# A first block of 128 tokens summed by fetches instead of 64, and dense products with V over 384 columns instead of 448

## The chip, the cores and the metric

One core of a Trainium2 chip runs the kernel; the other cores are idle. The time is device microseconds of one execution on that core, and the median of three executions is what counts. Lower is better. TensorE is called PE here, its weight loads PEld, VectorE DVE, ScalarE ACT, GpSimd POOL and SyncE SP.

## What is computed

Two decoder layers over 512 tokens of width 1024: three parallel token mixers, cross attention to 256 memory tokens, and PEER, a retrieval over 16384 single-neuron experts. The change lies in the last part of PEER. Cut to what matters, after each of 8 heads has chosen its 16 experts for a token (`idx`, with softmax weights `gates`):

```python
def block(args):
    hh, ii, gg = args
    u = u_tab[ii]
    act = jax.nn.gelu(jnp.einsum('bthkd,btd->bthk', u, hh).astype(F32)) * gg
    vv = v_tab[ii]
    return jnp.einsum('bthk,bthkd->btd', act.astype(h.dtype), vv)
```

So each token's output is a weighted sum of 8 x 16 = 128 rows of V, each of 1024 float32 numbers.

## The kernel before

**The expert stage** (`experts_stage`, line 1655) runs once in each of the two layers. It has two halves.

The first half computes all dot products with U. For each of 128 blocks of 128 experts (`n`), SP loads a 512 KB tile of U, ACT rounds it to float32r (`uh`, line 1914), DVE makes the remainder (`ul`, line 1989), PE does 24 products of 512 columns (line 1848), ACT applies GELU, and SP stores the block of 128 x 512 numbers (`gelu_of_dots`). Between these steps DVE and POOL choose each token's experts, and PE turns the choice into a dense table of weights, 16 tokens at a time (`products`, line 1859: 32 small products; results copied out by ACT and stored by SP in `gates_by_token`).

The second half computes the sums with V in two ways that share the tokens between them.

- **Dense, for the tokens from `FEW` on.** It is done in 128 steps, one for each block of 128 rows of V. In a step, SP loads `v` (line 1773) and, every fourth step, the stored GELU values and weights of four blocks (`act` and `gate`, lines 1767 and 1768). DVE multiplies act by gate (line 2098). ACT rounds V (`vh`, line 1945) and the product (`ah`, line 1947), DVE makes the remainders `vl` (line 2100) and `al` (line 2102), and PE does 24 products (line 1882), three for each of eight banks, with as many columns as there are dense tokens: 448. The tiles of V and their parts come in pairs: ACT can round block n only when PE has finished block n-2, and SP can load block n only when DVE has used block n-2.
- **By fetching, for the first `FEW` = 64 tokens.** Each has 128 chosen rows. The tokens lie on partitions 0 to 63 with the first 64 of their rows, and again on partitions 64 to 127 with the other 64. For each slot c, POOL issues two indirect DMAs (lines 1835 and 1836): 128 single numbers of `gelu_of_dots`, and 128 rows of V, 4 KB each. DVE then *joins* the slot (`join`, line 2055): a tiny product (line 2060) and a pass over 1024 columns that adds the scaled rows to `acc` (line 2066). There are three buffers for rows, and POOL fetches slot c only after join c-3. There are 64 joins, put behind step 10 + 7c/4.

**What sets the order.** Each engine runs its instructions in the order in which the code writes them. On DVE, `joins` puts join c behind a step's three operations. In the first layer's second half DVE also carries `TableWork` for the next layer (`advance`, between steps 6 and 108, most of it between steps 24 and 68), and SP stores its 7.6 MB of tables at steps 104, 109, 114 and 119. At the end the upper 64 partitions of `acc` are sent down by a DMA (`other`), both halves are added to X, and the dense sums are copied out, transposed in 32 blocks and added to X in 8 pieces.

Of the kernel before, what the change touches and what calls it, by code (L numbers as in the profile page):

```python
# [21 lines left out]
P = 128  # L22
D = 1024
T = 512
L = 2
TB = T // P
# [9 lines left out]
SLOTS = PH * TOPK  # L36
GCH = 64
GSCALE = 4096.0
FEW = 64
GE = 4  # L40
RING = 3
LEVELS = [64, 32, 16, 8, 4, 2, 1]
# [1 line left out]
F32 = mybir.dt.float32  # L44
# [3 lines left out]
U32 = mybir.dt.uint32  # L48
ALU = mybir.AluOpType
# [1605 lines left out]
def experts_stage(nc, m, io, l, h_hi, h_lo, val, idx, sc, few, u, below, picks, gates_dram, dots_dram, psum):  # L1655
# [5 lines left out]
    HT = 32  # L1661
    T0 = FEW
    N = T - T0
    NBT, NH = N // BT, N // HT
    HS = SLOTS // 2
    NG = 3
    JOIN0 = 10
    KEY0, CH0, LIST0, HOT0, V0 = 2, 7, 17, 45, 122
    hkk = [P, PH, TOPK, TOPK]
    wide = [P, G, P, Q]  # L1670
    with ExitStack() as ctx, stage(nc, "u_hi", "u_lo", "dot_mm", "gelu_done", "dots_out0", "dots_out1",
# [1 line left out]
                                   "listed", "turned", "list_copied", "gate_lo", "ids_made", "hot_i", "hot_j", "weighed", "gate_mm", "gate_copied",  # L1673
                                   "gate_out0", "gate_out1", "v_in0", "v_in1", "g_in0", "g_in1", "d_in0", "d_in1", "v_hi", "v_lo", "gated",
                                   "act_hi", "act_lo", "y_mm", "bank_done", "x_added",
                                   "picked", "spread", "weighed_few", "joined", "few_in", "folded", "y_copied", "y_copied_v", "y_turned", *TableWork.SEMS) as s:
        sb = lambda n, sh, dt=F32: ctx.enter_context(buffer(nc, n, sh, dt))
        lower = lambda n, sh, dt=F32: below.enter_context(buffer(nc, n, sh, dt))
        uh = [lower(f"uh{i}", [P, KD, P], F32R) for i in range(RING)]
# [2 lines left out]
        with ExitStack() as early:  # L1682
            def kept(ctx):
                tmp = lambda n, sh, dt=F32: ctx.enter_context(buffer(nc, n, sh, dt))
                return tmp, lambda n, sh, dt=F32: [tmp(f"{n}{i}", sh, dt) for i in range(2)]

            tmp, _ = kept(early)
            lists = tmp("lists", [P, 4, T], F16)
            flat = tmp("flat", [P, SLOTS])
            own = tmp("own", [P, P])  # L1690
            ids_b = tmp("ids_b", [P, 2, HS], U32)
            w_b = tmp("w_b", [P, HS])
            iota = tmp("iota", [P, P])
            ids = tmp("ids", [P, P, Q], F16)
            with ExitStack() as choosing:
                tmp, two = kept(choosing)
                rest = tmp("rest", [P, 4, 256])
                cand = two("cand", [P, PH, TOPK * TOPK])
                pos = tmp("pos", [P, PH, TOPK], U32)
                idxf = two("idxf", [P, PH, 2, TOPK], F16)  # L1700
                best = two("best", [P, PH, TOPK])
                ab_i = tmp("ab_i", [P, 2, SLOTS], U32)
                ab = tmp("ab", [P, 2, SLOTS], F16)
                hot = [two(f"hot{i}", hkk, F16) for i in range(2)]
                numbers = tmp("numbers", [P, TOPK])
                which = tmp("which", [P, TOPK, TOPK], F16)
                top, den = tmp("top", [P, PH]), tmp("den", [P, PH])
                out3 = two("out3", [P, 3, SLOTS])
            tmp, two = kept(early)
            hot_j = two("hot_j", wide, F16)  # L1710
            hot_i = tmp("hot_i", wide, F16)
            part = two("part", [P, 2, G, P, Q], F16)
            held = two("held", [P, P, HT])
# [3 lines left out]
        scratch = [sb(f"half{i}", [P, G5 // 2, J5, C5]) for i in range(2)]  # L1717
        rows = [sb(f"rows{i}", [P, D]) for i in range(NG)]
        acc = sb("acc", [P, D])
        other = sb("other", [P, D])  # L1720
        ys = [x[:].rearrange("p a b c -> p (a b c)").rearrange("p (k t) -> p k t", k=4) for x in scratch]
        vv = [sb(f"v{i}", [P, D]) for i in range(2)]
        vh = [sb(f"vh{i}", [P, D], F32R) for i in range(2)]
# [10 lines left out]
        row0 = l * PK  # L1734
        pick, pick_w, pick_d, token = picks
# [2 lines left out]
        rows_here = lambda c: 32 * (l * len(range(c % NG, HS, NG)) + c // NG + 1)  # L1738
        joins = {}
        for c in range(HS):  # L1740
            joins.setdefault(JOIN0 + c * 7 // 4, []).append(c)
        fw = lambda t: t[:].rearrange("p k e -> p (k e)")
        dot_bank = lambda n: psum[:, n % 2, :]
        list_bank = lambda tb: psum[:, 6 + tb % 2, :]
        with nc.Block() as block:
            @block.sync
            def _(sp):
# [27 lines left out]
                for n in range(PK):  # L1775
                    if 1 <= n and n + 2 < PK:
                        load_u(n + 2)
                    if n:
                        store_dots(n - 1)
                    c, r = divmod(n - HOT0 - 8, 4)  # L1780
                    if 0 <= c < NH and r == 0:
                        store_gates(c)
                    if n == CH0 + 17:
                        sp.wait_ge(s["picked"], 1)
                        sp.dma_start(pick[FEW:], ids_b[0:FEW]).then_inc(s["spread"], 16)
                        sp.dma_start(pick_w[FEW:], w_b[0:FEW]).then_inc(s["spread"], 16)
                    if n == V0:
                        for c in range(2):
                            sp.wait_ge(gate_out[c], 16 * (NH // 2))
                            sp.wait_ge(dots_out[c], 16 * (V0 // 2 - 1))  # L1790
                        load_v(0)
                        load_v(1)
# [6 lines left out]
                for n in range(2, PK):  # L1799
                    load_v(n)  # L1800
                    if work is not None and n in (104, 109, 114, 119):
                        work.store(sp, (n - 104) // 5)
                sp.wait_ge(s["joined"], HS)
                sp.dma_start(other[0:FEW], acc[FEW:]).then_inc(s["folded"], 16)
                if work is not None:
                    work.stored(sp)

# [1 line left out]
            def _(pool):  # L1809
# [14 lines left out]
                    if tb + 2 < TB:  # L1824
                        sums(tb + 2)

                pool.wait_ge(s["spread"], 32)
                pool.wait_ge(s["dot_mm"], PK)
                for c in range(2):
                    pool.wait_ge(gate_out[c], 16 * (NH // 2))  # L1830
# [8 lines left out]
            def _(pe):  # L1839
# [59 lines left out]
                for half in range(2):  # L1899
                    pe.wait_ge(s["y_copied"], 2 * half + 2)  # L1900
                    pe.wait_ge(s["y_copied_v"], 2 * half + 2)
                    for b in range(TB):
                        for k in range(4):
                            mm = nc.tensor.transpose(psum[:, 4 * half + b, k * P:(k + 1) * P], ys[half][:, k, b * P:(b + 1) * P], m.ident[:])
                        mm.then_inc(s["y_turned"], 1)
# [77 lines left out]
            def _(v):  # L1983
                st = Steps(v, s["dve_step"])
# [57 lines left out]
                def pick_few():  # L2042

                    o3 = out3[0]
                    st.link(v.scalar_tensor_tensor(flat[0:FEW, :], o3[0:FEW, 0, :], float(P), o3[0:FEW, 1, :], ALU.mult, ALU.add))
                    for to, half in ((pick, 0), (ids_b, 1)):
                        from_ = flat[0:FEW, half * HS:(half + 1) * HS]
                        st.then(v.tensor_scalar(to[0:FEW, 0, :], from_, float(row0 * P), None, ALU.add))
                        st.then(v.tensor_scalar(to[0:FEW, 1, :], from_, float(T), token[0:FEW, :], ALU.mult, ALU.add))
                    st.then(v.tensor_copy(pick_w[0:FEW, :], o3[0:FEW, 2, 0:HS]))  # L2050
                    st.then(v.tensor_copy(w_b[0:FEW, :], o3[0:FEW, 2, HS:]))
                    st.settle()
                    v.engine_nop().then_inc(s["picked"], 1)

                def join(c):
                    if c == 0:
                        v.wait_ge(s["spread"], 32)
                    v.wait_ge(m.rows_picked[c % NG], rows_here(c))
                    d = pick_d[:, c:c + 1]
                    v.tensor_tensor(d, d, pick_w[:, c:c + 1], ALU.mult).then_inc(s["weighed_few"], 1)  # L2060
                    v.wait_ge(s["weighed_few"], c + 1)
                    if c == 0:
                        v.tensor_scalar(acc[:], rows[0][:], pick_d[:, 0:1], None, ALU.mult).then_inc(s["joined"], 1)
                    else:
                        v.wait_ge(s["joined"], c)
                        v.scalar_tensor_tensor(acc[:], rows[c % NG][:], pick_d[:, c:c + 1], acc[:], ALU.mult, ALU.add).then_inc(s["joined"], 1)
# [78 lines left out]
                for n in range(2, PK):  # L2145
# [8 lines left out]
                            work.last(v)  # L2154
                    for c in joins.get(n, ()):
                        join(c)
                for half in range(2):
                    v.memset(ys[half][:, :, 0:T0], 0.0).then_inc(s["few_in"], 1)
                v.wait_ge(s["joined"], HS)
                v.wait_ge(s["folded"], 16)  # L2160
                for x in (acc, other):
                    v.tensor_tensor(m.X[0:FEW, 0, :], m.X[0:FEW, 0, :], x[0:FEW], ALU.add).then_inc(s["few_in"], 1)
                    v.wait_ge(s["few_in"], 3 if x is acc else 4)
                for k in range(1, KD, 2):
                    v.wait_ge(s["bank_done"], k + 1)
                    v.tensor_copy(ys[k // 4][:, k % 4, T0:], psum[:, k, 0:N]).then_inc(s["y_copied_v"], 1)
                for half in range(2):
                    for b in range(TB):
                        v.wait_ge(s["y_turned"], TB * half + b + 1)
                        x = m.X[:, b, half * W:(half + 1) * W]  # L2170
                        v.tensor_tensor(x, psum[:, 4 * half + b, :], x, ALU.add).then_inc(s["x_added"], 1)

# [233 lines left out]
def expert_layer(nc, m, io, l, sm, psum):  # L2406

    c = COL["norm_ffn"][0]
    with ExitStack() as base, ExitStack() as below:
        picks = [base.enter_context(buffer(nc, n, [P, *sh], dt)) for n, sh, dt in  # L2410
                 (("pick", [2, SLOTS // 2], U32), ("pick_w", [SLOTS // 2], F32), ("pick_d", [SLOTS // 2], F32), ("token", [1], F32))]
        h = below.enter_context(hi_lo(nc, "h", [P, KD, T]))
        u = [below.enter_context(buffer(nc, f"u{i}", [P, D], F32)) for i in range(RING)]
        val = below.enter_context(buffer(nc, "val", [P, TB, 2 * PH, TOPK], F32))
# [120 lines left out]
```

## Time and profile before

| | us |
|---|---|
| median of 3 runs | 5094.56 |
| lowest, highest | 5085.47, 5105.86 |
| the profiled execution | 5116.41 |
| its span, first to last instruction | 5114.7 |
| mean granted TensorE clock, as a share of 2.4 GHz | 0.961 |

The profiled execution is 22 us (0.4%) above the median, and 1.7 us of it lie outside the span. The two second halves of the expert stage take from 1994.2 to 2653.6 us (first layer) and from 4454.3 to 5093.1 us (second layer) of the span. A row of the profile's groups gives a line, an engine, an operation and its operands, the busy time, the mean of one, and then the idle time of the engine before them with what ended it. Matmul records overlap: each is as long as its latency, so the pace of PE is read from the distance between starts.

### The profile page before, as it was taken

What the parts mean: (1) busy time and instruction counts of PE and PEld (TensorE: products, weight loads), DVE (VectorE), ACT (ScalarE), POOL (GpSimd) and SP (SyncE); (2) the same over time, 40 slices, a digit from 0 to 9 for tenths busy, and PEclk for the clock granted to TensorE, in tenths of its full rate; (3) what the DMA queues carried; (4) which work ended last, traced back from release to release, by engine and by line L of the source; (5) the groups of instructions that cost most, each with busy time, mean ns of one, the idle gap of its engine ahead of it and who ended that gap; (6) DMA issues with size and microseconds to landing.
All of it is one profiled execution on the core that took longest, in us unless ns stands there. A gap on an engine that the chain in (4) does not pass through costs nothing. (4 is left out here: it accounts for less than half of the span.)

```text
span 5114.7 us, 57498 instructions
## 1 busy us (share of the span) xinstructions
PE 4700.7 (92%) x23144; PEld 3955.0 (77%) x23144; DVE 2729.9 (53%) x4469; ACT 1747.2 (34%) x2141; POOL 478.7 (9%) x332
## 2 busy tenths in 40 slices
PE   5799689889999999999989977887999999999998
PEld 4577667667888888988978765675788888889997
DVE  6422544337975533787652145443698554256665
ACT  3322332323335543333332232322333555223333
POOL 0000210000300000222200011000021000012220
PEclk9899888989999999999999988999999999999999
DMA  4323023212446555777852211320244566578785
GB/s 174 154 83 131 22 78 134 95 58 71 143 142 206 205 197 193 259 248 252 286 192 99 99 70 68 116 107 32 79 146 143 190 206 209 176 238 264 253 265 188
DMA packets 339048, 801.64 MB, mean 157 GB/s; under 512 B 25441, under 2 KB 202465, under 8 KB 319841
## 3 DMA queue, kind: packets, MB, share of 16 engines
q1 hardware_dynamic: 316256, 730.79, 42.3%
q0 software_dynamic: 22528, 67.19, 3.9%
q8 instruction: 184, 3.01, 0.2%
q14 instruction: 80, 0.65, 0.0%
HBM read 633.17 MB, written 159.91 MB: 155 GB/s over the span
## 5 line engine op out<-in xcount | busy, mean ns | idle before, releaser
L1882 PE MATMUL psum<-al,vh 128*128 128x448 f32 x2048 | 757.2, 370 | 22.9 <-DVE al L2102 22.6
L1882 PE MATMUL psum<-ah,vl 128*128 128x448 f32 x2048 | 755.3, 369 | 0.0
L1882 PE MATMUL psum<-ah,vh 128*128 128x448 f32 x2048 | 755.1, 369 | 0.0
L1989 DVE TENSOR_TENSOR ul<-u,uh 128x1024 fp32r<-128x1024 f32 x256 | 364.5, 1425 | 613.1 <-ACT uh L1914 610.9
L306 DVE TENSOR_TENSOR w_lo<-w,w_hi 128x1024 fp32r<-128x1024 f32 x200 | 244.3, 1225 | 743.2 <-ACT w_hi L301 741.8
L1945 ACT CAST vh<-v 128x1024 fp32r<-128x1024 f32 x256 | 269.1, 1051 | 852.7 <-PE psum L1882 642.8
L2100 DVE TENSOR_TENSOR vl<-v,vh 128x1024 fp32r<-128x1024 f32 x256 | 313.8, 1226 | 419.7 <-ACT vh L1945 392.5
L1848 PE MATMUL psum<-h_lo,uh 128*128 128x512 f32 x2048 | 517.4, 395 | 13.8 <-DVE ul L1989 13.8
L1848 PE MATMUL psum<-h_hi,ul 128*128 128x512 f32 x2048 | 507.5, 390 | 0.0
L1848 PE MATMUL psum<-h_hi,uh 128*128 128x512 f32 x2048 | 505.8, 389 | 0.0
L1848 PEld LDWEIGHTS psum<-h_lo,uh 128*128 128x128 f32 x2048 | 380.9, 189 | 93.0 <-DVE ul L1989 16.3
L1848 PEld LDWEIGHTS psum<-h_hi,ul 128*128 128x128 f32 x2048 | 385.4, 188 | 81.5
L1848 PEld LDWEIGHTS psum<-h_hi,uh 128*128 128x128 f32 x2048 | 384.4, 188 | 79.9
L1882 PEld LDWEIGHTS psum<-al,vh 128*128 128x128 f32 x2048 | 386.8, 189 | 66.0 <-DVE vl L2100 26.9
L1882 PEld LDWEIGHTS psum<-ah,vh 128*128 128x128 f32 x2048 | 386.7, 189 | 37.0
L1882 PEld LDWEIGHTS psum<-ah,vl 128*128 128x128 f32 x2048 | 386.9, 189 | 36.8
L1920 ACT ACTIVATE ge<-psum 128x512 f32<-128x512 f32 x256 | 153.2, 598 | 746.1 <-PE psum L1848 745.9
L1835 POOL DMA_INDIRECT pick_d<-gelu_of_dots,pick x128 | 137.6, 1075 | 1939.9 <-DMA gelu_of_dots<-ge 1092.3
L1914 ACT CAST uh<-u 128x1024 fp32r<-128x1024 f32 x256 | 266.2, 1041 | 96.0 <-DMA u<-in_peer_u 94.7
L301 ACT CAST w_hi<-w 128x1024 fp32r<-128x1024 f32 x200 | 209.7, 1052 | 185.2 <-PE psum L289 171.3
L280 PE MATMUL psum<-hT_lo,w_hi 128*128 128x512 f32 x960 | 248.5, 400 | 14.8 <-DVE w_lo L306 10.6
L280 PE MATMUL psum<-hT_hi,w_lo 128*128 128x512 f32 x960 | 241.3, 393 | 0.0
(436 smaller groups left out, 6754.2 us busy)
## 6 DMA issues: line engine op xcount, KB each, us to landing
u<-in_peer_u SPq DMA_DIRECT2D x256, 512.0 KB, 3.8
v<-in_peer_v SPq DMA_DIRECT2D x256, 512.0 KB
gelu_of_dots<-ge SPq DMA_DIRECT2D x256, 256.0 KB, 2.1
gates_by_token<-held SPq DMA_DIRECT2D x28, 2048.0 KB, 7.5
act<-gelu_of_dots SPq DMA_DIRECT2D x64, 896.0 KB
gate<-gates_by_token SPq DMA_DIRECT2D x64, 896.0 KB
w<-in_w_fm SPq DMA_DIRECT2D x12, 2048.0 KB, 7.9
w<-in_w_gate SPq DMA_DIRECT2D x12, 2048.0 KB, 7.9
```

The costliest lines, as they stand in the source:

```text
L280: mm = matmul(self.ps[:, q, 0:self.N], w[:, k, :], a[:, k, 0:self.N], start=(x == 0 and k == 0), stop=(x == 2 and k == KD - 1))
L301: a.copy(self.shaped(self.hi[q % 2]), self.unit_of(p, q)).then_inc(self.s["hi_done"], 1)
L306: v.tensor_tensor(self.shaped(self.lo[q % 2]), self.unit_of(p, q), self.shaped(self.hi[q % 2]).bitcast(F32), ALU.subtract).then_inc(self.s ...
L1835: pool.indirect_dma_start(pick_d[:, c:c + 1], None, every_dot, bass.IndirectOffsetOnAxis(ap=pick[:, 1, c:c + 1], axis=0)).then_inc(m.rows_ ...
L1848: mm = nc.tensor.matmul(dot_bank(n), w[r][:, k, :], h[:, k, :], start=(x == 0 and k == 0), stop=(x == 2 and k == KD - 1))
L1882: mm = nc.tensor.matmul(psum[:, k, 0:N], w[p][:, k * P:(k + 1) * P], q[p][:], start=(n == 0 and x == 0), stop=(n == PK - 1 and x == 2))
L1914: a.copy(fw(uh[r]), u[r][:]).then_inc(s["u_hi"], 1)
L1920: a.activation(ge[n % 2][:], dot_bank(n), ACT.Gelu_apprx_tanh).then_inc(s["gelu_done"], 1)
L1945: a.copy(vh[p][:], vv[p][:]).then_inc(s["v_hi"], 1)
L1989: v.tensor_tensor(fw(ul[r]), u[r][:], fw(uh[r]).bitcast(F32), ALU.subtract).then_inc(s["u_lo"], 1)
L2100: v.tensor_tensor(vl[p][:], vv[p][:], vh[p][:].bitcast(F32), ALU.subtract).then_inc(s["v_lo"], 1)
```

## The change

`FEW` is 128. The whole first block of 128 tokens, one a partition, is summed by fetching, and the dense products have 384 columns. Each of the 128 partitions goes through all 128 slots of its token, so there are 128 fetches of 128 rows and 128 joins in each layer instead of 64. The joins begin behind step 6 and follow each other at 15/16 of a step. The second copy of the choice (`ids_b`, `w_b`), its DMAs and the fold of `acc` (`other`) are gone, and 24 sets of weight products are made instead of 28. At the end 24 blocks are transposed instead of 32, and 6 pieces are added instead of 8.

```diff
-FEW = 64
+FEW = P
@@ experts_stage @@
-    HS = SLOTS // 2
+    HS = SLOTS
     NG = 3
-    JOIN0 = 10
+    JOIN0 = 6
...
-            joins.setdefault(JOIN0 + c * 7 // 4, []).append(c)
+            joins.setdefault(JOIN0 + c * 15 // 16, []).append(c)
@@ SP @@
-                    if n == CH0 + 17:
-                        sp.wait_ge(s["picked"], 1)
-                        sp.dma_start(pick[FEW:], ids_b[0:FEW]).then_inc(s["spread"], 16)
-                        sp.dma_start(pick_w[FEW:], w_b[0:FEW]).then_inc(s["spread"], 16)
...
-                sp.wait_ge(s["joined"], HS)
-                sp.dma_start(other[0:FEW], acc[FEW:]).then_inc(s["folded"], 16)
@@ POOL @@
-                pool.wait_ge(s["spread"], 32)
+                pool.wait_ge(s["picked"], 1)
@@ PE, at the end @@
-                    for b in range(TB):
+                    for b in range(1, TB):
@@ DVE, at the end @@
-                for half in range(2):
-                    v.memset(ys[half][:, :, 0:T0], 0.0).then_inc(s["few_in"], 1)
                 v.wait_ge(s["joined"], HS)
-                v.wait_ge(s["folded"], 16)
-                for x in (acc, other):
-                    v.tensor_tensor(m.X[0:FEW, 0, :], m.X[0:FEW, 0, :], x[0:FEW], ALU.add).then_inc(s["few_in"], 1)
-                    v.wait_ge(s["few_in"], 3 if x is acc else 4)
+                v.tensor_tensor(m.X[:, 0, :], m.X[:, 0, :], acc[:], ALU.add).then_inc(s["few_in"], 1)
```

What stands in a row on DVE, in the middle of the second layer's second half, where it has no other work. A step is the product of `act` and `gate`, then `vl`, then `al`; `acc` marks a join. Before:

```order
L2060 TENSOR_TENSOR pick_d<-pick_d,pick_w 128x1
L2066 SCALAR_TENSOR_TENSOR acc<-rows_419,pick_d,acc 128x1024
L2098 TENSOR_TENSOR act_434<-act_434,gate_436 128x448
L2100 TENSOR_TENSOR vl_427<-v_423,vh_425 128x1024
L2102 TENSOR_TENSOR al_431<-act_434,ah_429 128x448
L2098 TENSOR_TENSOR act_434<-act_434,gate_436 128x448
L2100 TENSOR_TENSOR vl_428<-v_424,vh_426 128x1024
L2102 TENSOR_TENSOR al_432<-act_434,ah_430 128x448
```

Now:

```order
L2046 TENSOR_TENSOR pick_d<-pick_d,pick_w 128x1
L2052 SCALAR_TENSOR_TENSOR acc<-rows_415,pick_d,acc 128x1024
L2084 TENSOR_TENSOR act_427<-act_427,gate_429 128x384
L2086 TENSOR_TENSOR vl_421<-v_417,vh_419 128x1024
L2088 TENSOR_TENSOR al_425<-act_427,ah_423 128x384
L2046 TENSOR_TENSOR pick_d<-pick_d,pick_w 128x1
L2052 SCALAR_TENSOR_TENSOR acc<-rows_413,pick_d,acc 128x1024
```

A join stood behind four steps of seven; now one stands behind every step, and once in fifteen steps two.

The same engine in the first layer, where the tables of the next layer are made (lines 897, 898 and 900 are passes over 2048 columns). Before:

```order
L897 TENSOR_TENSOR pc_tail<-bc,pr 128x16x128
L898 TENSOR_TENSOR half_215<-bc,pi 128x2048
L2098 TENSOR_TENSOR act_232<-act_232,gate_234 128x448
L2100 TENSOR_TENSOR vl_225<-v_221,vh_223 128x1024
L2102 TENSOR_TENSOR al_229<-act_232,ah_227 128x448
L900 TENSOR_TENSOR pc_tail<-pc_tail,half_215 128x16x128
```

Now:

```order
L897 TENSOR_TENSOR pc_tail<-bc,pr 128x16x128
L898 TENSOR_TENSOR half_213<-bc,pi 128x2048
L2046 TENSOR_TENSOR pick_d<-pick_d,pick_w 128x1
L2052 SCALAR_TENSOR_TENSOR acc<-rows_216,pick_d,acc 128x1024
L2084 TENSOR_TENSOR act_229<-act_229,gate_231 128x384
L2086 TENSOR_TENSOR vl_222<-v_218,vh_220 128x1024
L2088 TENSOR_TENSOR al_226<-act_229,ah_224 128x384
L900 TENSOR_TENSOR pc_tail<-pc_tail,half_213 128x16x128
```

The table passes stand where they stood, by steps, and the added joins stand between them and the next step's operations.

## Rows read from the trace of the kernel before

**Rows 1.** The page: two groups, one of PE and one of POOL.

```profile
L1882 PE MATMUL psum<-al,vh 128*128 128x448 f32 x2048 | 757.2, 370 | 22.9 <-DVE al L2102 22.6
...
L1835 POOL DMA_INDIRECT pick_d<-gelu_of_dots,pick x128 | 137.6, 1075 | 1939.9 <-DMA gelu_of_dots<-ge 1092.3
```

**Rows 2.** PE's timeline: start, length, instructions; 448, 512 and 256 columns.

```profile
4599.67 0.37 PE L1882 MATMUL psum<-ah,vl 128*128 128x448 f32 x1
...
4604.63 0.37 PE L1882 MATMUL psum<-ah,vl 128*128 128x448 f32 x1
...
4402.56 1.98 PE L1848 MATMUL psum<-h_hi,uh 128*128 128x512 f32 x8
4404.37 1.98 PE L1848 MATMUL psum<-h_lo,uh 128*128 128x512 f32 x8
...
107.31 1.12 PE L2313 MATMUL psum<-memT_hi,w_lo 128*128 128x256 f32 x8
...
108.27 1.12 PE L2313 MATMUL psum<-memT_hi,w_hi 128*128 128x256 f32 x8
```

**Rows 3.** Busy time, granted clock, DMA share and GB/s by stretch, second halves.

```profile
core 0: us, PE busy (x) PEld busy (x) DVE busy (x) ACT busy (x) POOL busy (x), PEclk, DMA share, GB/s
4520.00:5040.00 520.00, 519.63 (x2516) 471.64 (x2515) 323.67 (x435) 157.83 (x209) 123.39 (x118) 1.00 0.79 258
...
2123.95:2351.75 227.80, 220.01 (x1058) 199.67 (x1057) 197.20 (x279) 69.15 (x89) 58.60 (x50) 0.99 0.78 250
2351.75:2527.65 175.90, 175.19 (x856) 160.16 (x855) 110.38 (x149) 57.85 (x74) 42.76 (x42) 1.00 0.82 266
2527.65:2614.78 87.13, 79.42 (x377) 71.57 (x376) 50.22 (x68) 24.37 (x32) 11.97 (x12) 0.97 0.87 298
2614.78:2653.57 38.79, 38.79 (x183) 35.16 (x183) 18.56 (x26) 10.90 (x16) 0.00 (x0) 0.97 0.42 122
...
2510.00:2560.00 50.00, 50.00 (x243) 45.41 (x243) 31.98 (x42) 14.71 (x20) 12.36 (x14) 1.00 0.96 336
```

**Rows 4.** DVE's timeline, second layer: idle time before it in brackets.

```profile
4609.48 1.23 DVE L2100 TENSOR_TENSOR vl<-v,vh 128x1024 fp32r<-128x1024 f32 x1 [2.66 <-ACT vh L1945]
4610.62 0.62 DVE L2102 TENSOR_TENSOR al<-act,ah 128x448 fp32r<-128x448 f32 x1
4611.16 0.15 DVE L2060 TENSOR_TENSOR pick_d<-pick_d,pick_w 128x1 f32<-128x1 f32 x1
4611.35 1.29 DVE L2066 SCALAR_TENSOR_TENSOR acc<-rows,pick_d,acc 128x1024 f32<-128x1024 f32 x1
4612.55 0.62 DVE L2098 TENSOR_TENSOR act<-act,gate 128x448 f32<-128x448 f32 x1
```

**Rows 5.** DMA issues of the page: KB each, median us to landing where shown.

```profile
u<-in_peer_u SPq DMA_DIRECT2D x256, 512.0 KB, 3.8
v<-in_peer_v SPq DMA_DIRECT2D x256, 512.0 KB
...
gate<-gates_by_token SPq DMA_DIRECT2D x64, 896.0 KB
```

**Rows 6.** Who waited for whom from 4520 to 5050 us: total, times, longest.

```profile
ACT vh L1945 <- DMA v<-in_peer_v: 69.5, 16, 5.5
```

**Rows 7.** DVE's groups from 2123.95 to 2351.75 us, the first layer's steps with tables.

```profile
L2100 DVE TENSOR_TENSOR vl<-v,vh 128x1024 fp32r<-128x1024 f32 x44 | 53.9, 1224 | 25.3 <-ACT vh L1945 22.8 <-issue 2.4
L2066 DVE SCALAR_TENSOR_TENSOR acc<-rows,pick_d,acc 128x1024 f32<-128x1024 f32 x26 | 33.4, 1285 | 0.9
```

**Rows 8.** PE's timeline in the first half: one set of weight products.

```profile
1702.00 2.02 PE L1869 MATMUL psum<-part,hot_j 128*128 128x128 f16 x32
1703.82 2.09 PE L1848 MATMUL psum<-h_lo,uh 128*128 128x512 f32 x8
```

**Rows 9.** PE's and DVE's timeline at the end of the first layer's stage.

```profile
2653.78 3.66 PE L1904 MATMUL psum<-ident,half 128*128 128x128 f32 x32
2654.52 4.86 DVE L2171 TENSOR_TENSOR X<-psum,X 128x512 f32<-128x512 f32 x8
```

More of the change, by code:

```diff
@@ L1675, in experts_stage @@
                                    "act_hi", "act_lo", "y_mm", "bank_done", "x_added",
-                                   "picked", "spread", "weighed_few", "joined", "few_in", "folded", "y_copied", "y_copied_v", "y_turned", *TableWork.SEMS) as s:
+                                   "picked", "weighed_few", "joined", "few_in", "y_copied", "y_copied_v", "y_turned", *TableWork.SEMS) as s:
         sb = lambda n, sh, dt=F32: ctx.enter_context(buffer(nc, n, sh, dt))
@@ L1690, in experts_stage @@
             own = tmp("own", [P, P])
-            ids_b = tmp("ids_b", [P, 2, HS], U32)
-            w_b = tmp("w_b", [P, HS])
             iota = tmp("iota", [P, P])
@@ L1719, in experts_stage @@
         acc = sb("acc", [P, D])
-        other = sb("other", [P, D])
         ys = [x[:].rearrange("p a b c -> p (a b c)").rearrange("p (k t) -> p k t", k=4) for x in scratch]
@@ L2045, in pick_few @@
                     st.link(v.scalar_tensor_tensor(flat[0:FEW, :], o3[0:FEW, 0, :], float(P), o3[0:FEW, 1, :], ALU.mult, ALU.add))
[L2046 to L2051, printed above, removed]
+                    st.then(v.tensor_scalar(pick[:, 0, :], flat[:], float(row0 * P), None, ALU.add))
+                    st.then(v.tensor_scalar(pick[:, 1, :], flat[:], float(T), token[:], ALU.mult, ALU.add))
+                    st.then(v.tensor_copy(pick_w[:], o3[:, 2, :]))
                     st.settle()
@@ L2055, in join @@
                 def join(c):
-                    if c == 0:
-                        v.wait_ge(s["spread"], 32)
                     v.wait_ge(m.rows_picked[c % NG], rows_here(c))
@@ L2167, in _ @@
                 for half in range(2):
-                    for b in range(TB):
-                        v.wait_ge(s["y_turned"], TB * half + b + 1)
+                    for b in range(1, TB):
+                        v.wait_ge(s["y_turned"], (TB - 1) * half + b)
                         x = m.X[:, b, half * W:(half + 1) * W]
@@ L2410, in expert_layer @@
         picks = [base.enter_context(buffer(nc, n, [P, *sh], dt)) for n, sh, dt in
-                 (("pick", [2, SLOTS // 2], U32), ("pick_w", [SLOTS // 2], F32), ("pick_d", [SLOTS // 2], F32), ("token", [1], F32))]
+                 (("pick", [2, SLOTS], U32), ("pick_w", [SLOTS], F32), ("pick_d", [SLOTS], F32), ("token", [1], F32))]
         h = below.enter_context(hi_lo(nc, "h", [P, KD, T]))
```

## The prediction

> **What bounds the kernel now.** I read the page's groups first [rows 1]: the products of line 1882 are the largest group (three groups of 2048, 6144 products over both layers), and PE sat idle only 22.9 us before them. So the second halves are set by PE wherever nothing else is late. Next its timeline [rows 2], for the pace: the same product of two neighbouring steps starts 4.96 us apart, 24 products later, so one of 448 columns takes 206.7 ns. Next the table of stretches [rows 3]: in the second layer, from 4520 to 5040 us, PE is busy 519.6 of 520 us at a granted clock of 1.00 (the level of 2.4 GHz); DVE has 62%, but the DMA engines have 79% of their time and move 258 GB/s. That is the resource nearest to PE. In the first layer's steps 24 to 68, where DVE also makes tables, DVE is busy 197.2 of 227.8 us, and a step takes 227.8/44 = 5.18 us, not 4.96: there DVE already sets the pace at times.
>
> The DMA rate checks against the sizes [rows 5]. A step loads 512 KB of V, a quarter of two loads of 896 KB (act is as large as gate), and 4/7 of a fetch of 512 KB: 1253 KB or 1.28 MB in 4.96 us, 259 GB/s.
>
> **Part by part.**
>
> *PE in the second halves.* By the same rows [rows 2] a product of 512 columns takes 1.81/8 = 226 ns and one of 256 columns 0.96/8 = 120 ns, each with its own weights. That excludes a floor from weight loads near 207 ns. The slope is 0.415 ns a column. For 384 columns the line through those two gives 173 ns, and the slope taken from 448 columns gives 180 ns. A step of 24 then needs 4.15 to 4.32 us on PE. PE alone would gain 0.64 to 0.81 us in each step.
>
> The Trainium skill, "TensorE: Matmul & The Clock Gate", section "Back-to-back issue gap", gives an isolated gap of N/2.4 + 2.5 ns; that would be 189 ns at 448 columns, where the row shows 206.7, and 162.5 ns or 3.9 us a step at 384. The row decides, and nothing below uses it.
>
> *DMA.* A step now loads 512 KB of V, a quarter of 2 x 768 KB, and 16/15 of a fetch: 512 + 384 + 546 = 1442 KB, 1.48 MB. Per token the fetches move more than the dense way saved. Two stretches [rows 3] bound the rate. From 2510 to 2560 us 336 GB/s were moved and PE was never idle: 1.48/0.336 = 4.40 us a step. From 2527.65 to 2614.78, where the tables are stored in large pieces, 298 GB/s were moved while PE lost 7.7 us: 1.48/0.298 = 4.96 us. I take 4.6 us (321 GB/s): nearer to the first, since there are no stores in most steps; above it, since act and gate still come as one lump every fourth step. V of the step behind that lump is late even now: ACT waited for V 16 times between 4520 and 5050 us, for 69.5 us in all [rows 6], hidden by about 2 us of slack in a step. A shorter PE step takes 0.7 us of that slack away.
>
> *DVE.* By the starts [rows 4]: `vl` 1.14 us, `al` 0.54, a join 1.39 (11.16 to 12.55), and the product with the gates as long as `al`. The two short ones shrink by 64/448 to 0.46. A step needs 1.14 + 2 x 0.46 + 16/15 x 1.39 = 3.5 us. In the second layer that fits in 4.6 us, and the join lies where DVE idled before `vl` (2.66 us in that row). In the first layer's 44 steps with tables it doesn't: 47 joins instead of 26 [rows 7] add 21 x 1.39 = 29 us to 197.2, the 88 short operations give back 7, so 219 us of work. The idle time left there is 30.6 us, 25.3 of it waiting for `vh`, which a late DVE no longer does. With 5 to 10 us of it left the stretch takes 224 to 229 us, against 227.8. I count it at nothing, with -4 and +10 as its ends. The gain on PE is lost there whole: the added joins cover it.
>
> *POOL.* Two issues of about 1.08 us for each slot [rows 1], every 4.3 us or more: not a bound. Its wait for join c-3 stays; behind the wait only later fetches are queued. The removed DMAs and waits on SP and the fold were not on the path; I count them at nothing.
>
> *First halves.* Four sets of weight products fewer in each layer, on PE, which is never idle there. One takes 1.82 us [rows 8]: 8 x 1.82 = 15 us. Their masks on DVE, copies on ACT and stores go as well, beside PE's work.
>
> *Ends.* Eight transposes and two of eight additions fewer. The additions set the end, 4.86/8 = 0.6 us each [rows 9]: 2 x 1.2 = 2 us.
>
> **The sum**, at 4.6 us a step where DMA sets it:
> - second layer, 128 steps: 128 x 0.36 = -46
> - first layer, steps 0 to 23: 24 x 0.36 = -9
> - steps 24 to 67: 0
> - steps 68 to 103: 175.9 [rows 3] to 36 x 4.6 = 166: -10
> - the last 24 steps, 87.1 + 38.8 = 125.9 us now. The first sixteen must also store 7.6 MB: 16 x 1.48 + 7.6 = 31.2 MB, at 317 GB/s (midway between the two rates) 98.5 us; eight more at 4.6 are 37: 135 us, +9. This part gets longer, since the DMA engines no longer have room for the stores.
> - first halves -15, ends -2
>
> Together -73 us: the profiled execution would go from 5116.4 to 5043. It stood 22 us above the median; the change is taken off the median: 5094.6 - 73 = 5022 us.
>
> **The rivals.**
>
> *PE keeps the bound* (4.32 us a step). For it: the 50 us at 336 GB/s without an idle moment, and 1.48 MB in 4.32 us are only 342 GB/s. Against it: V comes late already at 258 GB/s. It gives -82 for the second layer, -15, -3, -20 and +2 for the parts of the first (31.2 MB at 336 GB/s, then eight steps), and -17: 5094.6 - 135 = 4959 us. The Trainium skill, "DMA: Bandwidth & Descriptors", section "Where 436 GB/s comes from", names about 358 GB/s as the limit of HBM for a core; by it a step's 1.48 MB would take 4.1 us, less than PE's, which is this case. No stretch [rows 3] shows more than 336.
>
> *DMA takes all of it back* (298 GB/s, 4.96 us a step). For it: the stretch with the stores is the only one in which the demand was above what was delivered for long, and 128 scattered rows are added every step. It gives 0 for the second layer, 0, +8, +3 and +18 for the first, and -17: 5107 us, no change that can be measured.
>
> *The fetches come too late: slower.* Place: DVE's wait in `join` for the rows of slot c. Behind it on DVE stand the next step's three operations, and PE waits for those. Now POOL has three joins' lead, 3 x 7/4 = 5.25 steps or 26 us; then it has 2.8 steps, 13 us at 4.6. A round takes the two issues (2.15 us), the landing, and the join (1.44): with a landing of L us behind the issue a step can't be shorter than (3.6 + L)/2.81. It decides from L = 9.4 us (4.6 us a step), and makes the kernel measurably slower from about 10.5. At L = 12 a step takes 5.55 us: +75 for the second layer, +40 for the first's steps without tables, +18 and +18 for those with tables and stores, -17: 5229 us. The trace doesn't show L. A load of 512 KB lands in 3.8 us in the first half [rows 5]; three times that under a full load would do it.
>
> The Trainium skill, in the same page's section "Anatomy of one DMA — SWDGE (gpsimd) path", fits 2.0 us plus bytes/436e3 for a DMA that GpSimd issues, 3.2 us for 512 KB. That speaks against this rival; no row here shows it.
>
> **How the numbers follow.** Forecast (steps of 4.45 to 4.8 us, 4993 to 5061) 0.52; PE's bound 0.20; DMA takes it back 0.16; late fetches 0.12. About 0.5% (25 us) is what a measurement of this kernel can tell from no change. Faster by more: 0.52 + 0.20 = 0.72. Within it: 0.16. Slower: 0.12. The range of 8 in 10 leaves out the late fetches and little of the rest: from 4950, below PE's bound by the pace of 173 ns in part of the steps, to 5100, nearly all of the third case. The forecast's own range is 4990 to 5065.
>
> **What would show it.** PE's starts: 24 products of 384 columns in 4.15 to 4.32 us when nothing is late. In the second layer's second half: DMA share over 0.9, 310 to 340 GB/s, PE idle 5 to 8% of the time, and its releaser `vl` or `al` behind `vh` behind V's DMA, once in four steps. In the first layer, steps 24 to 67: DVE over 95% busy, 224 to 238 us. The last 24 steps there: longer than 126 us. In the first halves 48 sets of products, 15 us less. I am wrong if DVE waits before line 2046 for rows (late fetches), if PE is never idle in the second layer (its bound), or if its pace at 384 columns is above 190 ns.

## The result and the profile after

| | before | changed |
|---|---|---|
| median of 19 runs each, us | 5097.2 | 5107.75 |
| lowest to highest | 5085.5 to 5119.9 | 5100.0 to 5118.8 |
| ratio, with its 95% interval | | 1.0022 (1.0012 to 1.0031) |
| the profiled execution's span, us | 5114.7 | 5116.3 |
| mean granted clock | 0.961 | 0.947 |

Nothing was gained: 0.2% slower, where 1.4% faster was forecast. The spans of the two profiled executions differ by 1.6 us, so they can be compared part by part. The one of the kernel before lies 19 us above its median and the changed kernel's 10 us above, so 9 us of the 10.6 between the medians can't be placed in these traces.

The page of the changed kernel, its busy times and the groups that answer to [rows 1], with ACT's rounding of V beside them (busy time, mean ns, then idle time before and what ended it):

```profile
PE 4559.5 (89%) x22872; PEld 3908.2 (76%) x22872; DVE 2821.4 (55%) x4677; ACT 1706.1 (33%) x2133; POOL 801.7 (16%) x588
...
L1873 PE MATMUL psum<-al,vh 128*128 128x384 f32 x2048 | 717.1, 350 | 169.1 <-DVE al L2088 168.9
...
L1873 PEld LDWEIGHTS psum<-al,vh 128*128 128x128 f32 x2048 | 402.9, 197 | 195.7 <-DVE vl L2086 190.9
...
L1936 ACT CAST vh<-v 128x1024 fp32r<-128x1024 f32 x256 | 268.8, 1050 | 726.5 <-DMA v<-in_peer_v 390.6
```

PE's idle time before the dense products rose from 22.9 to 169.1 us, and V's DMA now ends the largest part of ACT's idle time before the rounding of V. The trace gives 208.0 us of that wait, 44 times, for the kernel before, and 390.6 us, 98 times, for this one.

The stretches of the changed kernel that answer to [rows 3]: length, busy time of PE, PEld, DVE, ACT and POOL with their counts, granted clock, DMA share, GB/s. The first two are the whole second halves of the two layers.

```profile
1987.60:2659.40 671.80, 574.25 (x3073) 558.23 (x3072) 514.25 (x756) 198.72 (x266) 300.92 (x256) 0.94 0.84 285
4455.40:5095.70 640.30, 568.75 (x3072) 558.24 (x3072) 447.61 (x637) 190.40 (x257) 293.99 (x256) 0.95 0.85 285
...
4520.00:5040.00 520.00, 460.97 (x2489) 451.92 (x2488) 372.38 (x533) 154.21 (x207) 253.32 (x221) 0.95 0.88 295
```

The same two halves of the kernel before:

```profile
1994.50:2653.60 659.10, 639.69 (x3073) 580.84 (x3072) 448.52 (x631) 203.13 (x266) 138.54 (x128) 0.99 0.77 252
4454.30:5093.10 638.80, 635.31 (x3073) 577.44 (x3072) 381.21 (x512) 193.33 (x257) 133.32 (x128) 1.00 0.76 247
```

So the second layer's half went from 638.8 to 640.3 us (4.99 and 5.00 us a step), the first layer's from 659.1 to 671.8. PE's own pace did fall as it should. Its timeline, three of 25 products in a row:

```profile
4620.09 0.33 PE L1873 MATMUL psum<-al,vh 128*128 128x384 f32 x1
4620.26 0.33 PE L1873 MATMUL psum<-ah,vl 128*128 128x384 f32 x1
...
4624.25 0.33 PE L1873 MATMUL psum<-al,vh 128*128 128x384 f32 x1
```

From 4620.09 to 4624.25 lie 24 products: 4.16 us a step, 173 ns a product. Of the 640.3 us of the second layer's half, 128 x 4.16 = 532 are this work and 71.5 are PE idle, in 36 stalls. Of the remaining 36, about 30 are the price of the lower clock: 15 of the 36 stalls are followed by 9 to 18 products that start further apart than 0.173 us, most of them 0.32. The mean clock agrees: 0.95 over 640 us is 64 us at 1.2 GHz instead of 2.4, which loses half of them, 32. The rest lies around the stalls themselves, where the products don't overlap.

**One stall, read through.** SP's, ACT's and PE's timelines of the changed kernel, 4700 to 4722 us; idle time before an instruction stands in brackets.

```profile
4700.81 0.33 SPq L1770 DMA_DIRECT2D v<-in_peer_v  x1
4701.18 0.43 SPq L1764 DMA_DIRECT2D act<-gelu_of_dots  x1
4701.66 0.51 SPq L1765 DMA_DIRECT2D gate<-gates_by_token  x1
4704.72 16.25 SPq L1770 DMA_DIRECT2D v<-in_peer_v  x4
```

```profile
4714.85 1.04 ACT L1936 CAST vh<-v 128x1024 fp32r<-128x1024 f32 x1 [6.84 <-DMA v<-in_peer_v]
4715.80 0.51 ACT L1938 CAST ah<-act 128x384 fp32r<-128x384 f32 x1
4716.87 1.05 ACT L1936 CAST vh<-v 128x1024 fp32r<-128x1024 f32 x1 [0.56 <-DMA v<-in_peer_v]
```

```profile
4717.77 0.41 PE L1873 MATMUL psum<-al,vh 128*128 128x384 f32 x1 [2.99 <-DVE al L2088]
...
4720.04 0.52 PE L1873 MATMUL psum<-ah,vh 128*128 128x384 f32 x1
4720.36 0.52 PE L1873 MATMUL psum<-al,vh 128*128 128x384 f32 x1
```

Act and gate are issued at 4701.2 and 4701.7, 1.5 MB together. The next load of V goes behind them at 4704.7. ACT waits 6.84 us for V, DVE makes the remainders, and PE starts again at 4717.77 after 2.99 us of idling. Then its products start 0.32 us apart instead of 0.173: from 4718.4 to 4721.6 us the granted clock was 0.50, the level of 1.2 GHz. The DMA engines from 4705 to 4720 us, and then the stretch at half clock:

```profile
4705.00:4715.00 10.00, 9.78 (x57) 9.45 (x55) 6.99 (x11) 1.61 (x3) 5.93 (x6) 1.00 1.05 370
4715.00:4720.00 5.00, 2.23 (x8) 2.26 (x9) 4.04 (x6) 2.84 (x4) 1.69 (x3) 0.83 0.86 298
4718.40:4721.60 3.20, 3.20 (x11) 3.20 (x11) 3.17 (x6) 0.51 (x1) 2.01 (x2) 0.50 0.60 231
```

They are full for 10 us and then are not. Over the half they are busy 85% of the time. My reading, which the experiments test: that is no limit of the rate but a queue with too little asked for in advance.

V is not the only thing that is late. In this stall DVE first waited for fetched rows, and only then for ACT's rounding of V:

```profile
4712.22 0.20 DVE L2046 TENSOR_TENSOR pick_d<-pick_d,pick_w 128x1 f32<-128x1 f32 x1 [1.51 <-DMA rows<-in_peer_v,pick]
...
4715.93 1.23 DVE L2086 TENSOR_TENSOR vl<-v,vh 128x1024 fp32r<-128x1024 f32 x1 [1.72 <-ACT vh L1936]
```

With V in time, `vl` could have started at most 1.72 us earlier, so that part of the 2.99 us is V's and the rest is not. In most of the larger stalls DVE waits for `gate`, which stands in the queue just before V, and then 1.5 to 2.9 us more for V. In four short stalls, 4.5 us of PE's idle time together, rows were late and V was not. The waits of the second layer's half, from 4455 to 5096 us (in all, times, longest):

```profile
ACT vh L1936 <- DMA v<-in_peer_v: 199.1, 49, 8.5
PE psum L1873 <- DVE al L2088: 71.5, 36, 4.6
DVE act L2084 <- DMA gate<-gates_by_token: 42.4, 22, 5.1
DVE pick_d L2046 <- DMA rows<-in_peer_v,pick: 24.2, 15, 3.4
```

### The profile page after: what moved, and what is told of

Its sections match the earlier page's. It is cut to its first block and busy times, and to the rows that moved or that the text cites. A ratio compares the mean times of both kernels' runs of the same rounds, so it can differ in the third digit from the quotient of the medians.

```text
span 5116.3 us, 57523 instructions
## 1 busy us (share of the span) xinstructions
PE 4559.5 (89%) x22872; PEld 3908.2 (76%) x22872; DVE 2821.4 (55%) x4677; ACT 1706.1 (33%) x2133; POOL 801.7 (16%) x588
## 5 line engine op out<-in xcount | busy, mean ns | idle before, releaser
L1873 PE MATMUL psum<-al,vh 128*128 128x384 f32 x2048 | 717.1, 350 | 169.1 <-DVE al L2088 168.9
L1873 PE MATMUL psum<-ah,vl 128*128 128x384 f32 x2048 | 708.2, 346 | 0.0
L1873 PE MATMUL psum<-ah,vh 128*128 128x384 f32 x2048 | 706.8, 345 | 0.0
L1873 PEld LDWEIGHTS psum<-al,vh 128*128 128x128 f32 x2048 | 402.9, 197 | 195.7 <-DVE vl L2086 190.9
L1826 POOL DMA_INDIRECT pick_d<-gelu_of_dots,pick x256 | 274.0, 1070 | 1660.9 <-DMA gelu_of_dots<-ge 1075.2
L1936 ACT CAST vh<-v 128x1024 fp32r<-128x1024 f32 x256 | 268.8, 1050 | 726.5 <-DMA v<-in_peer_v 390.6
L1873 PEld LDWEIGHTS psum<-ah,vl 128*128 128x128 f32 x2048 | 402.9, 197 | 0.1
L1873 PEld LDWEIGHTS psum<-ah,vh 128*128 128x128 f32 x2048 | 402.2, 196 | 0.0
L1827 POOL DMA_INDIRECT rows<-in_peer_v,pick x256 | 320.9, 1253 | 79.9 <-issue 79.9
L2052 DVE SCALAR_TENSOR_TENSOR acc<-rows,pick_d,acc 128x1024 f32<-128x1024 f32 x254 | 326.3, 1285 | 9.3 <-DVE pick_d L2046 0.3
```

The lines of the kernel that those rows point to most:

```text
L1826: pool.indirect_dma_start(pick_d[:, c:c + 1], None, every_dot, bass.IndirectOffsetOnAxis(ap=pick[:, 1, c:c + 1], axis=0)).then_inc(m.rows_ ...
L1827: pool.indirect_dma_start(rows[c % NG][:], None, every_v, bass.IndirectOffsetOnAxis(ap=pick[:, 0, c:c + 1], axis=0)).then_inc(m.rows_picke ...
L1873: mm = nc.tensor.matmul(psum[:, k, 0:N], w[p][:, k * P:(k + 1) * P], q[p][:], start=(n == 0 and x == 0), stop=(n == PK - 1 and x == 2))
L1936: a.copy(vh[p][:], vv[p][:]).then_inc(s["v_hi"], 1)
```

## The experiments

Three theories for why a step takes 5.0 us and not 4.16. **A, a late tile of V**: its load stands behind the lump of act and gate, with two buffers. **B, full DMA engines**: no more bytes can be moved. **C, DVE**: the joins push back the next step's operations.

**No fetches and no joins.**

```diff
-        for c in range(HS):
+        for c in range(0):
             joins.setdefault(JOIN0 + c * 15 // 16, []).append(c)
@@ POOL @@
-                for c in range(HS):
+                for c in range(0):
@@ DVE, at the end @@
-                v.wait_ge(s["joined"], HS)
-                v.tensor_tensor(m.X[:, 0, :], m.X[:, 0, :], acc[:], ALU.add).then_inc(s["few_in"], 1)
```

> The changed kernel without fetches and joins; the first 128 tokens get no expert sum. Three theories of why a step of the second layer's second half takes 5.0 us instead of PE's 4.16. A (a late tile of V): V's load stands in one queue behind the lump of act and gate, with only two buffers for V; the DMA engines are not full on average. B (DMA full): the bytes of a step can't be moved faster. C (DVE): the joins push the next step's operations back. All three expect this kernel to run at PE's pace: 4.16 us a step, 128 steps in 536 us instead of 640, few stalls. In all about 4880 us. If steps stay above 4.5 us, something else (the act and gate lump alone, or the chain over ACT and DVE) holds PE.

Measured: 4887.2 us, 0.9574 (0.9558 to 0.9591) of the kernel before. The second layer's half of this kernel:

```profile
4336.00:4872.10 536.10, 534.38 (x3073) 532.02 (x3072) 276.14 (x380) 186.75 (x257) 0.00 (x0) 1.00 0.69 216
```

The first 128 tokens get no expert sum here. 4.19 us a step and 1.7 us idle. So the lump and the chain over ACT and DVE don't hold PE back by themselves, and all that fetching costs is 5107.8 - 4887.2 = 221 us.

**All fetches, but DVE's pass covers one column.**

```diff
-                        v.scalar_tensor_tensor(acc[:], rows[c % NG][:], pick_d[:, c:c + 1], acc[:], ALU.mult, ALU.add).then_inc(s["joined"], 1)
+                        v.scalar_tensor_tensor(acc[:, 0:1], rows[c % NG][:, 0:1], pick_d[:, c:c + 1], acc[:, 0:1], ALU.mult, ALU.add).then_inc(s["joined"], 1)
```

> All fetches stay, but DVE's pass of a join covers 1 column instead of 1024 (only the first column of the first 128 tokens' expert sum is right). DVE's work in a step falls from 3.5 to 2.3 us, the bytes stay. A and B: nothing gained in the second layer (4.8 to 5.0 us a step; about 5090 us with some gain in the first layer's steps with tables). C: PE's pace there, 4.2 to 4.4 us a step, about 4920 us in all.

Measured: 5062.9 us, 0.9922 (0.9905 to 0.9938). The second layer's half:

```profile
4423.50:5053.70 630.20, 567.58 (x3073) 559.09 (x3072) 313.71 (x637) 188.62 (x257) 262.09 (x256) 0.95 0.86 290
```

4.92 us a step: of the 104 us above the kernel without fetches, DVE's passes are 10. C falls in the second layer. In the first layer's half, 646 us against 672, they are 26.

**All joins, but only the first three slots fetched.**

```diff
-                for c in range(HS):
+                for c in range(NG):
@@ join @@
-                    v.wait_ge(m.rows_picked[c % NG], rows_here(c))
-                    d = pick_d[:, c:c + 1]
+                    if c < NG:
+                        v.wait_ge(m.rows_picked[c], 32 * (l + 1))
+                    d = pick_d[:, c % NG:c % NG + 1]
```

> All 128 joins stay on DVE at full width, but only the first three slots are fetched and their buffers are joined again and again (the first 128 tokens' expert sum is wrong). The DMA engines lose 546 KB a step (1442 to 896 KB). A and B: PE's pace in the second layer, 4.2 to 4.3 us a step, and the first layer's steps 24 to 67 at DVE's 5.1; about 4930 us. C: no change, 5.0 us a step, 5105 us.

Measured: 4929.8 us, 0.9663 (0.9647 to 0.9679). The two halves, first layer, then second:

```profile
1974.20:2572.30 598.10, 554.31 (x3072) 542.44 (x3072) 511.79 (x756) 199.16 (x266) 5.82 (x6) 0.97 0.66 210
4368.60:4912.80 544.20, 536.59 (x3073) 534.11 (x3072) 445.82 (x637) 189.25 (x257) 6.57 (x6) 0.99 0.68 215
```

4.25 us a step in the second layer, with all of DVE's work. The transfers of the fetches, with POOL's issues and every wait for late rows, are 178 of the 221 us. That leaves A, B and the late rows themselves, which the two versions with four buffers for rows take up.

**Three buffers for V.** Nothing is left out here; the bytes are the same.

```diff
-        vv = [sb(f"v{i}", [P, D]) for i in range(2)]
+        vv = [sb(f"v{i}", [P, D]) for i in range(3)]
@@ load_v @@
-                    if n >= 2:
-                        sp.wait_ge(s["v_lo"], n - 1)
-                    sp.dma_start(vv[n % 2][:], tile_at(io["peer_v"], row0 + n)).then_inc(v_in[n % 2], 16)
+                    if n >= 3:
+                        sp.wait_ge(s["v_lo"], n - 2)
+                    sp.dma_start(vv[n % 3][:], tile_at(io["peer_v"], row0 + n)).then_inc(v_in[n % 3], 16)
```

> The whole changed kernel with three buffers for V instead of two, so that each load of V is issued a step earlier; the same bytes, the same joins. A: V is hardly late any more; steps of 4.4 to 4.6 us in the second layer, PE idle under 4%, granted clock back to 1.00, about 5020 us. B: the same 5.0 us a step and 297 GB/s, 5105 us. C: the same 5.0 us.

Measured: 4983.1 us, 0.9772 (0.9752 to 0.9792), 37 us below what was expected. 4 KB a partition gave 125 us. The second layer's half, and who waited for the loads of V, with the time from issue to landing:

```profile
4395.80:4963.20 567.40, 542.51 (x3072) 536.30 (x3071) 446.90 (x637) 190.79 (x257) 302.94 (x256) 0.99 0.94 322
...
  ACT vh L1936: 146.3, 39
DMA to landing us min/median/max: 3.3/7.2/17.8
```

The same lines of the changed kernel, with its two buffers:

```profile
  ACT vh L1936: 390.6, 98
DMA to landing us min/median/max: 3.4/4.7/14.6
```

A load of V now takes longer to land, 7.2 us instead of 4.7, and is late less than half as often, since it is asked for a step earlier. 322 GB/s instead of 285 for the same bytes: B falls as what sets 5.0 us, and A stands, in a wider form. Act and gate stand in the same queue, so the third buffer lets SP issue them a step earlier too: DVE's wait for gate over both layers went from 79.2 us, 38 times, to 19.7 us, 5 times. What is shown is that the loads of SP's queue were asked for too late, not that V alone was.

**The control: three buffers for V in the kernel before**, the same edit.

> The kernel before (64 tokens by fetching, 448 columns) with three buffers for V. If the third buffer is worth 2.3% only because it takes the changed kernel's late V away, this control gains little: in the second layer PE is idle 0.4 us in 520 already. At most the first layer's stalls around the table stores and the first steps, 10 to 20 us: about 5085 us. If it gains 50 us or more, the third buffer is a gain by itself and says nothing on the change.

Measured: 5086.2 us, 0.9975 (0.9958 to 0.9992). The third buffer gives that kernel 14 us (against 5100.6 measured beside it), the changed one 125.

**Act and gate in four quarters behind V's loads**, with two buffers for V.

```diff
+                def load_quarter(g, q):
+                    cs = slice(q * (NH // GE), (q + 1) * (NH // GE))
+                    sp.dma_start(act[g % 2][:, q, :], tile_at(dots_dram, g * GE + q)[:, T0:]).then_inc(d_in[g % 2], 16)
+                    sp.dma_start(gate[g % 2][:, cs].rearrange("p c r t -> p c (r t)"),
+                                 gates_dram.rearrange("c p (i t) -> p c i t", t=HT)[:, cs, g * GE:(g + 1) * GE, :].rearrange("p c i t -> p c (i t)")
+                                 ).then_inc(g_in[g % 2], 16)
@@ load_v, behind V's dma_start @@
+                    g = n // GE + 1
+                    if g < PK // GE:
+                        for q in ((), (0,), (1, 2), (3,))[n % GE]:
+                            if q == 0 and g >= 2:
+                                sp.wait_ge(s["act_lo"], (g - 1) * GE)
+                            load_quarter(g, q)
```

> The changed kernel, two buffers for V, but act and gate of the next four blocks come in four quarters behind the loads of V, not as one lump ahead of V. Same bytes. If the lump is what makes V late, steps of 4.5 to 4.7 us in the second layer and about 5030 us in all. If the depth of two alone does it, or the volume, no change: 5105 us.

Measured: 4999.0 us, 0.9800 (0.9772 to 0.9829), 109 us less than the changed kernel; the second layer's half is 568.8 us, 4.44 a step. This went further than the 5030 us expected. Either repair alone takes most of the stall away: the lump and the depth of two buffers do it together. The waits of the second layer's half, beside those of the changed kernel above:

```profile
ACT vh L1944 <- DMA v<-in_peer_v: 209.0, 69, 5.9
PE psum L1881 <- DVE al L2096: 25.7, 28, 2.5
```

ACT waits as long for V as before, 209 us and 199, but in more and shorter waits, and PE idles 25.7 us instead of 71.5. So the sum of ACT's waits doesn't give the price: waits that the slack covers cost PE nothing. This repair also asks for act and gate earlier, by up to two steps, and DVE's wait for gate over both layers is 1.8 us, once, instead of 79.2.

**Both repairs.**

> Both: quarters and three buffers for V. With three buffers the DMA engines are at a share of 0.98 and 336 GB/s in the second layer already, so what is left there is the volume: 1.48 MB at 336 GB/s is 4.4 us a step. So no more than 10 us beyond the 4983 us with three buffers alone. If it falls by 30 us or more, the rate itself was held down by the lump.

Measured: 4962.6 us, 0.9729 (0.9698 to 0.9761), 20 us beyond three buffers alone, twice what was allowed for, though with four runs of each the two intervals still overlap a little. From 4520 to 4900 us it moves 345 GB/s at a DMA share of 0.99, so the 336 GB/s that the expectation took for the limit wasn't one.

**The product with the gates before the tables' piece and the join**, with three buffers for V.

```diff
+                gate_v(2)
                 for n in range(2, PK):
                     low_v(n)
+                    if n + 1 < PK:
+                        gate_v(n + 1)
```

(`gate_v` holds what `low_v` did first, the product of act and gate.)

> Three buffers for V, and DVE multiplies act and gate of the next step before it makes the tables' piece and the join, not after them, so that ACT's rounding of act need not wait for them (45 us of waiting in 380 us with three buffers). If DVE's order holds PE back in what is left, most in the first layer's steps 24 to 67, 4950 to 4970 us. If DVE's amount of work does (5.1 us a step there), no change: 4983 us.

Measured: 4990.5 us, 0.9790 (0.9763 to 0.9817), no gain over the 4983.1 with three buffers alone. DVE's order isn't what holds PE back.

**The control for both repairs: the kernel before with them.** The edit is as above, with pieces of 4, 4, 3 and 3.

> The kernel before (64 tokens, 448 columns) with both repairs, quarters of act and gate (4, 4, 3 and 3 of 14 pieces) and three buffers for V. It is the control for the changed kernel with both, 4963 us. If late V was what took the changed kernel's gain, PE's pace at 448 columns bounds this one and it stays near 5080 us; the change is then worth some 120 us under the same loads. If it falls below 5040 us, a good part of the 2.7% were the repairs alone.

Measured: 5079.9 us, 0.9968 (0.9954 to 0.9981). Under the same loads the change is worth 5079.9 - 4962.6 = 117 us. By the two traces 74 of them are in the second layer's half (626.5 to 552.9 us), 36 in the first layer's (648.5 to 612.6) and 8 outside the two.

**The tables' pieces at 3 units a step instead of 5**, on top of both repairs.

```diff
-                            owed = advance(second, WIDE - 3 * SMALL, owed)
+                            owed = advance(second, 3 * SMALL, owed)
```

> The changed kernel with both repairs, and the tables' pieces on DVE in the first layer put out at 3 units a step instead of 5, over some 73 steps instead of 44. DVE's work: 3.5 us a step plus 0.9 instead of 1.5. If DVE's amount of work is the bound in that stretch (97% busy at 5.1 us a step), 15 to 30 us less than 4963: about 4940 us. If it is the lumps of 2.3 us passes, whatever their number, no change.

Measured: 4955.8 us, 0.9712 (0.9696 to 0.9729), 7 us less than both repairs alone: half of the smallest gain expected, and within the noise of the two runs. The work moved and its cost went with it. By DVE's starts, steps 24 to 67 of the first layer went from 228.5 to 198.6 us, and steps 68 to 103, which now carry pieces too, from 153.6 to 177.5; the first layer's half fell by 9 us in all.

**The same with four buffers for fetched rows.**

```diff
-    NG = 3
+    NG = 4
```

> The same with four buffers for fetched rows instead of three, so that a fetch has 3.75 steps' lead instead of 2.8. DVE waited for rows 13 times, 17 us in 380, in the second layer. If these waits reach PE, another 5 to 20 us less; if DVE only waits there when it has time, or if the DMA engines are full (share 0.99 with both repairs), no change.

Measured: 4925.3 us, 0.9656 (0.9642 to 0.9669). This is the fastest version, and 30 us of it came with the fourth buffer, more than the 5 to 20 expected: once V is in time, late rows do reach PE. DVE's wait for rows fell from 44.5 to 4.1 us. Its second layer, a part of it and then the whole half:

```profile
4520.00:4900.00 380.00, 379.83 (x2190) 379.22 (x2189) 328.63 (x469) 135.12 (x183) 280.06 (x190) 1.00 1.00 352
...
4375.10:4912.00 536.90, 533.64 (x3073) 532.16 (x3072) 447.28 (x637) 188.81 (x257) 376.62 (x256) 1.00 0.97 340
```

PE is idle 0.2 of 380 us, at full clock, while the DMA engines move 352 GB/s. In the second layer fetches, joins and dense products all run at PE's pace, 4.19 us a step, the same as without any fetch.

**Four buffers for fetched rows in the changed kernel, and nothing else.**

> The changed kernel with four buffers for fetched rows and nothing else, two buffers for V and the lump as they are. It tests the rival of the prediction in which fetches come too late: DVE waited for rows 26 times, 38 us in all. If they were a cause on the path, 20 us or more less than 5108. If late V is the cause, V comes as late as before, and fetches issued earlier compete with it: 5095 to 5115 us.

Measured: 5095.0 us, 0.9997 (0.9987 to 1.0008), 13 us less than the changed kernel, within what was expected if V's lateness is the cause. Late fetches cost little as long as V is late: no wait of DVE for rows is left, and ACT's wait for V in the second layer's half is 199.1 us, as before.

## Why the prediction was wrong

- **PE's pace: right.** 173 ns and 4.16 us a step were measured, at the lower of the two bounds worked out (173 and 180 ns).
- **The DMA term: the step that failed.** "I take 4.6 us (321 GB/s)" for a step; 5.00 was measured, and the second layer gave +1.5 us where -46 stood in the sum. The error lies in the way the bound was made. Bytes divided by a rate read from a stretch in which PE was already waiting took that rate, 298 GB/s, for a limit, and the rate of 50 good microseconds, 336, for the other. Neither was one: the changed kernel moves 285 at a share of 0.85, and the version with deeper buffers 352 with PE never idle. What set the step was how late V came: how much is asked for in advance, and what stands before it in the queue. The sentence on V's lateness and the 0.7 us of lost slack named this. It was used to choose a number between two rates, and had no price of its own. The late `gate` of the same queue was in neither.
- **A term that was missing: the clock.** Products at half clock follow 15 of the 36 stalls. They cost about 30 us in the second layer's half, 0.24 us a step, beside 0.56 us of idling. The rows before showed it, 0.97 in the stretch with the most stalls for its length [rows 3], and the prediction drew nothing from it.
- **The first layer.** Its steps without tables gained nothing either: by DVE's starts, steps 0 to 23 went from 128.2 to 131.3 us and steps 68 to 103 from 175.1 to 181.8, where -9 and -10 were forecast. The cause is the same: with three buffers for V they take 122.3 and 155.2. In the steps with tables, 24 to 67, "nothing, with -4 and +10" was right, and so was its reason, DVE's work: 231.7 to 234.5 us, and still 230.6 with three buffers. The last steps, with the stores, took 3 us more, where +9 was forecast.
- **First halves.** -15 forecast. The two first halves and the stages between them shortened by 6.9 and 4.7 us: 12 measured. The ends gave 1 us in the second layer, as forecast.
- **The signs.** PE's releaser, `al` behind `vh` behind V's DMA, and its frequency, 36 stalls in 128 steps, came as written. The sizes did not: PE idle 11% and not 5 to 8, the DMA share 0.85 and not over 0.9, 285 GB/s and not 310 to 340. DVE did wait for rows, which was named as a sign of being wrong.
- **The rivals.** "DMA takes all of it back", 5107 us with a chance of 0.16, gave the measured time, but by luck, for the reason that it named did not hold: the engines were not full. PE's bound became real only with the repairs. Late fetches: they land after 7.6 us at the median and 10.4 at most, as these two lines of the changed kernel show, and the point worked out for them was 9.4 to 10.5. So they were at the edge, 26 waits and 37.7 us. They were worth 13 us when repaired alone and 30 on top of the other repairs.

```profile
  DVE pick_d L2046: 37.7, 26
DMA to landing us min/median/max: 4.2/7.6/10.4
```

- **The Trainium skill**, "DMA: Bandwidth & Descriptors", section "Anatomy of one DMA — SWDGE (gpsimd) path": an estimate by its fit is 3.2 us for such a fetch; here the shortest took 4.2 and the median 7.6, beside other transfers. The measurement decides. The limit of about 358 GB/s in the same page's section "Where 436 GB/s comes from" agrees with the 352 held for 380 us at a share of 1.00; for 10 us, in the stall above, the trace shows 370.

What stays open: how much of the loss is V's and how much is that of `gate` before it in the queue, since both repairs bring both forward; and why half clock follows some stalls and not others (it came after one of 1.81 us and did not after one of 2.88).

## What to carry to other kernels

When an edit makes the bound engine faster, every load that was just in time loses the same time of slack; price each one by when it is issued, what stands before it in its queue and when it is needed, not by bytes over a rate. A rate read where someone waits is a result and not a limit: look for DMA share below 1 beside an engine waiting for DMA, and try one buffer more before giving the change up. Here the same change was worth nothing with two buffers for V, 2.0% with three (5086.2 to 4983.1 us), and 2.3% with act and gate spread as well.

## What the runs showed of the hardware

- A product of 384 columns, with its own 128 x 128 weights in float32r, takes 173 ns; with 256, 448 and 512 columns it took 120, 207 and 226 ns. The 448 ones were off that line by 7 ns. In the control with both repairs they took less, with nothing changed on PE: 4.87 us for 24, by the two rows below, against 4.96 before. Why was not tried.

```profile
4599.85 0.36 PE L1890 MATMUL psum<-al,vh 128*128 128x448 f32 x1
...
4604.72 0.36 PE L1890 MATMUL psum<-al,vh 128*128 128x448 f32 x1
```

- The sixteen DMA engines moved 352 GB/s for 380 us, half of it loads of V and act in rows of 1.5 to 4 KB, over a third fetches of scattered rows of 4 KB, and the rest pieces of 512 bytes.
- PE's clock falls in a stream with short stalls too: in the second layer's half of the changed kernel, with 36 stalls of 0.2 to 4.6 us, the mean granted clock was 0.95, and after 15 of them products started up to 0.32 us apart instead of 0.173.
